# A triangular inverse by blocks: the transposed inverse D is updated by its own product and a VectorE subtraction, where it was a transposed copy of E

### Which function is being tuned?

```python
m = jnp.where(strict, jnp.einsum('nbhik,nbhjk->nbhij', k_beta, k) * decay, 0.0)
eye = jnp.eye(CHUNK, dtype=m.dtype)
t_inv = lax.linalg.triangular_solve(eye + m, jnp.broadcast_to(eye, m.shape),
                                    left_side=True, lower=True)
u = jnp.einsum('nbhij,nbhjv->nbhiv', t_inv, v * beta[..., None])
w = jnp.einsum('nbhij,nbhjk->nbhik', t_inv, k_beta * jnp.exp(gcum)[..., None])
```

### Which lines change?

After it, steps 4 to 23 don't transpose E. `join_y` forms a second product of four matmuls, with XS as the first operand and D as the second, into the PSUM bank that took the transposes. VectorE subtracts it from D, waits for that to be complete (`link`), and then subtracts the first product from E as before. The transposes, the ScalarE copies and their semaphores are gone.

```diff
@@ act_program, mixer @@
             fn(g.XS[:, j % 2, :], ps[:, j % NT, :], ACT.Copy).then_inc(s.xcopy_done, 1)
-            if NT <= j - 2 < STEPS - NT:
-                act.wait_ge(s.turn_done, m * (STEPS - 2 * NT) + j - 2 - NT + 1)
-                fn(g.DD[:, (j - 2) % NT, :], ps[:, 5 + 2 * (j % 2), :], ACT.Copy).then_inc(s.dcopy_done, 1)
         log_exp_tables()
@@ dve_program @@
                 dve.wait_ge(s.e_done, m * STEPS + j - NT + 1)
                 dve.wait_ge(s.ymat_done, m * (STEPS - NT) + j - NT + 1)
+                if j < STEPS - NT:
+                    link(v.tensor_tensor(g.DD[:, k, :], g.DD[:, k, :], ps[:, bank + 1, :], ALU.subtract))
                 v.tensor_tensor(g.E[:, k, :], g.E[:, k, :], ps[:, bank, :], ALU.subtract).then_inc(s.e_done, 1)
@@ pe_program @@
             k = j % NT
             pe.wait_ge(s.xcopy_done, m * (STEPS - NT) + j - NT + 1)
             pe.wait_ge(s.e_done, m * STEPS + j - 1)
-            if j >= 2 * NT:
-                pe.wait_ge(s.dcopy_done, m * (STEPS - 2 * NT) + j - 2 * NT + 1)
             for h in range(HEADS):
                 c = slice(h * P, (h + 1) * P)
                 ins = mm(ps[:, 4 + 2 * (k % 2), c], g.DD[:, k, c], g.XS[:, k % 2, c], start=True, stop=True)
+            for h in range(HEADS if j < STEPS - NT else 0):
+                c = slice(h * P, (h + 1) * P)
+                ins = mm(ps[:, 5 + 2 * (k % 2), c], g.XS[:, k % 2, c], g.DD[:, k, c], start=True, stop=True)
             ins.then_inc(s.ymat_done, 1)
-
-        def join_turn(j):
-            k, at = j % NT, m * (STEPS - 2 * NT) + j - NT
-            pe.wait_ge(s.e_done, m * STEPS + j + 1)
-            if j >= NT + 2:
-                pe.wait_ge(s.dcopy_done, at - 1)
-            for h in range(HEADS):
-                c = slice(h * P, (h + 1) * P)
-                ins = nc.tensor.transpose(ps[:, 5 + 2 * (k % 2), c], g.E[:, k, c], ident)
-            ins.then_inc(s.turn_done, 1)
 
         for j in range(STEPS + 1):
             if j < STEPS:
                 join_x(j)
             if j > NT:
                 join_y(j - 1)
-            if NT <= j - 2 < STEPS - NT:
-                join_turn(j - 2)
```

More of the change, by code:

```diff
@@ L205, in build @@
             ab_t gates_in gates_out g_done gcol_mm gcol_done ug_done gb_mm eg_done kd_in kd_out egc_done
-            dec_in dec_out kk_mm m_done kt_done kd_done vt_done vb_done c_done xmat_done xcopy_done ymat_done turn_done dcopy_done
+            dec_in dec_out kk_mm m_done kt_done kd_done vt_done vb_done c_done xmat_done xcopy_done ymat_done
             e_done qdec_done ks_done r_done vn_mm vn_done o_mm o_copied ds_mm s_done osq_done oss_mm osr_done
```

### What did one profiled run look like?

The page is one execution under the profiler, slowest core; times in us unless marked ns, Lnnn a source line. Parts: engine busy times, 40 slices in busy tenths (PEclk is TensorE's granted clock), DMA queues, the critical chain, the costliest instruction groups (busy, mean ns, idle before and its releaser), DMA issues.

```text
span 3669.3 us, 43216 instructions
## 1 busy us (share of the span) xinstructions
PE 3487.7 (95%) x15924; PEld 2821.4 (77%) x15924; DVE 1727.0 (47%) x2346; ACT 1303.6 (36%) x1850; POOL 1253.6 (34%) x526
## 2 busy tenths in 40 slices
PE   8999998999999999999899999889998999999898
PEld 7888776778886788877687888658787877877577
DVE  3322456463314533145656331563686387345733
ACT  3222345442224422233544222453343244444343
POOL 4444322044443344432204444333322322342122
PEclk9999999999999999999999999989999999999999
DMA  4222211022222222221102222312211211231111
GB/s 153 97 97 95 74 66 41 4 98 93 97 98 80 81 97 92 97 81 64 52 1 86 97 93 97 105 63 81 71 62 46 81 63 53 81 106 61 46 52 58
DMA packets 76648, 280.97 MB, mean 77 GB/s; under 512 B 8512, under 2 KB 8640, under 8 KB 76128
## 3 DMA queue, kind: packets, MB, share of 16 engines
q1 hardware_dynamic: 75600, 274.66, 21.6%
q10 hardware_dynamic: 912, 4.39, 0.3%
HBM read 276.92 MB, written 2.10 MB: 76 GB/s over the span
## 4 chain that ended last, share of the span: by engine, by line
PE 86%; DVE 9%; issue 2%; ACT 2%; POOL 0%; ACTq 0%; DVEq 0%; POOLq 0%
PE ps L1408 15%; PE ps L1410 15%; PE ps L1409 15%; PE ps L1451 3%; PE ps L1453 3%; PE ps L1452 3%; PE ps L1875 3%; PE ps L1477 2%; PE ps L1475 2%; PE ps L1476 2%; PE ps L1861 2%; PE ps L1917 1%; PE ps L1801 1%; PE ps L1651 1%; PE ps L1803 1%
## 5 line engine op out<-in xcount | busy, mean ns | idle before, releaser
L428 POOL TENSOR_TENSOR w_lo<-raw,w_hi 128x1024 fp32r<-128x1024 f32 x514 | 1241.9, 2419 | 2392.2 <-ACT w_hi L478 2391.8
L1408 PE MATMUL ps<-x_hi,w_hi 128*128 128x512 f32 x2624 | 1075.5, 410 | 4.7 <-issue 4.6
L1410 PE MATMUL ps<-x_hi,w_lo 128*128 128x512 f32 x2624 | 1025.9, 391 | 0.0
L1409 PE MATMUL ps<-x_lo,w_hi 128*128 128x512 f32 x2624 | 1025.4, 391 | 0.0
L478 ACT ACTIVATE w_hi<-raw 128x1024 fp32r<-128x1024 f32 x514 | 541.5, 1056 | 1125.9 <-PE ps L1410 593.3
L1408 PEld LDWEIGHTS ps<-x_hi,w_hi 128*128 128x128 f32 x2624 | 495.1, 189 | 128.5 <-issue 29.3
L1409 PEld LDWEIGHTS ps<-x_lo,w_hi 128*128 128x128 f32 x2624 | 494.9, 189 | 120.9 <-issue 22.5
L1410 PEld LDWEIGHTS ps<-x_hi,w_lo 128*128 128x128 f32 x2624 | 493.8, 188 | 104.6
L944 DVE TENSOR_TENSOR T<-T,ps 128x512 f32<-128x512 f32 x88 | 60.5, 688 | 567.7 <-PE ps L1410 557.9
L949 DVE TENSOR_TENSOR h_lo<-T,h_hi 128x512 f32 x88 | 236.9, 2693 | 10.8
L535 ACT ACTIVATE T<-ps 128x512 f32<-128x512 f32 x88 | 52.6, 598 | 360.1 <-PE ps L1410 354.6
(11 more groups left out here) (302 smaller groups left out, 5010.7 us busy)
## 6 DMA issues: line engine op xcount, KB each, us to landing
raw<-in_weights SPq DMA_DIRECT2D x514, 512.0 KB, 3.2
Y<-in_x_t SPq DMA_DIRECT2D x1, 2048.0 KB, 7.9
mem<-in_mem_t ACTq DMA_DIRECT2D x2, 1024.0 KB, 6.6
out_t<-Y SPq DMA_DIRECT2D x8, 256.0 KB, 2.2
ple_p<-in_p_t ACTq DMA_DIRECT2D x2, 512.0 KB, 4.8
mat<-in_mats SPq DMA_DIRECT2D x1, 768.0 KB, 11.4
masks<-in_masks ACTq DMA_DIRECT2D x1, 576.0 KB, 8.4
rope<-in_rope_b ACTq DMA_DIRECT2D x1, 512.0 KB, 6.6
```

What stands on the lines that cost most here:

```text
L428: pool.tensor_tensor(g.wl[:, k, :], g.raw[:, k, :], g.wh[:, k, :], ALU.subtract).then_inc(s.lo_ready, 1)
L1408: mm(out, wh[:, c], xh[:, kc, :], start=kc == 0, stop=False)
L1409: mm(out, wh[:, c], xl[:, kc, :], start=False, stop=False)
L1410: ins = mm(out, wl[:, c], xh[:, kc, :], start=False, stop=kc == DC - 1)
```

### What were the times without the change?

| | before |
|---|---|
| time, median of 3 runs | 3671.33 us (3670.92 to 3676.18) |
| time of the profiled execution | 3671.33 us |
| span of the profiled execution | 3669.3 us |
| mean granted TensorE clock | 0.981 |
| TensorE matmul (PE) busy | 3487.7 us (95%) |
| TensorE weight load (PEld) busy | 2821.4 us (77%) |
| VectorE (DVE) busy | 1727.0 us (47%) |
| ScalarE (ACT) busy | 1303.6 us (36%) |
| GpSimd (POOL) busy | 1253.6 us (34%) |
| chain that ended last, by engine | PE 86%, DVE 9%, issue 2%, ACT 2% |

### What did the forecast say?

TensorE was taken to bound the changed steps. Longer steps (17.8 us) plus late couplings where the shorter last steps begin (0.8 us) made 18.6 us more, for a forecast of 3690 us, range 3686.5 to 3694.5.

### Did it help?

Change in run time: +0.59%.

| | before | after |
|---|---|---|
| time, median of 5 runs each | 3676.0 us (3670.92 to 3676.73) | 3695.93 us (3694.37 to 3697.4) |
| span of the profiled execution | 3669.3 us | 3694.2 us |
| TensorE matmul (PE) busy | 3487.7 us | 3511.1 us |
| VectorE (DVE) busy | 1727.0 us | 1751.0 us |
| ScalarE (ACT) busy | 1303.6 us | 1280.4 us |

The changed kernel is slower: the ratio is 1.0059, with a 95% interval of 1.0047 to 1.0072. The direction is the predicted one; the time lies 1.4 us above the upper end of the range.

A forecast was written before the change was run, and what follows sets the result against it.

The forecast's parts named there:

- The direction and the main cause: Changed steps in two layers: TensorE bounds them and four matmuls replace four transpose passes; slower, chance 0.95.
- The price of a step: Each changed step: 0.44 us of transposes out, 0.89 us of second product in, so 2.22 us becomes 2.67 us.
- VectorE's slack: Steady steps: next coupling ready 2.2 us after TensorE's signal, needed at 2.67 us, so TensorE doesn't wait.
- Where the short last steps begin: Start of the 1.78 us last steps: coupling late by about 0.4 us a layer, 0.8 us in all.
- The sum for the joins: Both layers' joins: 17.8 us for longer steps plus 0.8 us at the last steps, 18.6 us more.
- The level that the sum was added to: Whole kernel before: 3671.33 us, to which 18.6 us was added for the forecast of 3690 us.
- The rest of the kernel, put at nothing: Code outside the joins: no term in the 18.6 us sum.
- A second product in four passes like the transposes: Second product in changed steps: four passes instead of eight, TensorE's work equal, about 3672 us; given little chance.

### Why was the prediction right in its mechanism and wrong in its range?

Below, a join is the stretch of 28 steps in one layer, from the first transpose of a coupling to the first matmul of the mixer's output, and a pass is one matmul record of the trace, 0.11 us.

- **The direction and the main cause: right.** The prediction said that TensorE bounds these steps and that the change gives it four more passes in each of 40. The granted clock was 1.00 and TensorE never idle, before and after, in the steady part of both joins. The step went from 2.22 to 2.68 us. With only those four passes added (each transpose of the kernel before issued twice, nothing more on VectorE) the kernel took 3695.19 us, as slow as the changed one. With all the new VectorE work but not the second product it took 3675.74 us, a ratio of 1.0004 to the kernel before, and its joins were 4.3 us shorter. The extra passes of TensorE are the cause of the slowdown.
- **The price of a step: nearly right.** It was put at 0.445 us, from 0.89 for a product less 0.44 for the transposes. The starts of one and the same line show steps of 2.680 us (18.76 us over seven) against 2.224 us (17.79 us over eight), which is 0.456 us, or 18.2 us in 40 steps instead of 17.8.
- **VectorE's slack: right.** The prediction expected the next coupling 2.2 us after TensorE's signal, with 2.67 us to spend. It ended 2.12 us after it (638.09 to 640.21 us), since the linked subtraction held the next one for 0.72 us and not 0.8. TensorE took the coupling up 2.51 us after the signal and didn't wait, so the slack was 0.39 us where 0.47 had been expected. Where the short last steps begin, TensorE was expected to wait about 0.4 us per layer; the trace has 0.39 us.
- **The sum for the joins: nearly right.** 18.6 us were forecast. In two profiles of the changed kernel the joins took 140.33 and 141.73 us, in two of the kernel before 122.09 and 121.16 us. The differences lie between 18.2 and 20.6 us, 19.4 us by the means.
- **The level that the sum was added to: wrong, by 2.2 us.** The forecast of 3690 us is 18.6 us on top of 3671.33 us, the time of the profiled execution and the median of the three runs then known. 39 runs of that kernel lie between 3667.9 and 3678.0 us with a mean of 3673.5 us. The profiled execution was a favourable one outside the joins: it ran through the pauses of TensorE near 375 and 1580 us at a granted clock of 1.00, while another execution of the same kernel had 0.73 and 0.80 there and spent 5.3 us more outside the joins. The range of 8 us was narrower than the 10 us over which the kernel before alone spreads. The three times known then already went up to 3676.18 us, and that should have widened it upward.
- **The rest of the kernel, put at nothing: wrong, by about 3.6 us.** The prediction added the sum for the joins to the level and gave no term for the code that the diff doesn't touch. The mean of 14 runs of the changed kernel is 3696.5 us, 23.0 us over the mean of those 39, and the joins explain 19.4 us of it. About 2 us go with TensorE's granted clock (an estimate from the runs). The mean clock of those 14 runs was 0.9802, against 0.9809 in 44 runs of the kernel before, and the kernel before took some 2.7 us more for each 0.001 less. At an equal mean clock of 0.980 the two kernels took 3697.1 and 3676.1 us, 21.0 us apart. The last 1.6 us or so aren't accounted for; the joins of one and the same kernel already differ by about 1 us from profile to profile. But for rounding, 2.2 us of level, 0.8 us in the joins and 3.6 us outside them make up the 6.5 us between the forecast of 3690 us and the mean.
- **What stays open.** Why the changed kernel met the low clock more often isn't shown. Its 14 runs had 0.980 or 0.981, while 13 of the 44 had 0.982 or more, which is hardly chance. Time added in the joins doesn't seem enough to bring it: with the transposes issued three times the clock was 0.980 to 0.982, and the kernel took 35.5 us more (medians) with joins 34.8 us longer. Time taken away doesn't raise it either: without the second product the joins were 4.3 us shorter and the clock was 0.977 to 0.979 (only three runs of other kernels had 0.979).

A second product in four passes like the transposes, which the prediction named as the strongest way to no slowdown, is refuted by the chain of waits, which shows eight passes and 0.89 us.

### What carries over to other kernels?

Where one engine has no idle time in a stretch, count its passes first: a float32 matmul of 128x128 cost two passes of 0.11 us here and a transpose one, so a transposed copy was half the price of a second product, and taking 40 copies from ScalarE gave nothing back. This holds while the chain through the other engines is shorter: without the second product a step took 2.11 us, not the 1.79 us of its sixteen passes. Before a difference of half a per cent is forecast as a time, look at how far the single runs of the kernel lie apart, and at whether the profiled one met its pauses at full clock. Add the change in a stage to the middle of the runs, not to the one execution that happens to have a trace, and compare the times of two kernels at an equal mean granted clock as well.

### What did the runs show of the hardware?

- The granted clock at one and the same pause of TensorE differs between executions of the same kernel: 1.00 in one and 0.73 in another over 370 to 382 us, with TensorE busy for 8.69 us in both. The time of a run goes with its mean granted clock: the unchanged kernel took 3668.1 us at 0.983 (mean of 3 runs) and 3676.1 us at 0.980 (mean of 19).
- Groups of transposes between matmuls didn't bring the clock down. With the transposes issued three times, 12 of the 28 passes of a step are transposes, and the busy time by stretch of that kernel shows:

```profile
645.00:690.00 45.00, 45.00 (x409) 45.00 (x408) 18.49 (x29) 17.66 (x30) 0.00 (x0) 1.00 0.01 1
```

  The Trainium skill (TensorE: Matmul & The Clock Gate, Part 4: PE-mode transpose) says that transposes don't count as TensorE work for the clock in the way that matmuls do. By that, stretches with more of them would risk the lower level. This trace shows no such fall for a mix with 16 matmul passes beside the 12: the clock stayed at 1.00. A stretch of transposes alone wasn't tried, so the sentence itself is neither confirmed nor refuted.
- The second product reads the tile that VectorE reduces right after it. Its passes took the same 0.89 us as those of y, so the swap of the two operands cost nothing.
